# Candidate sums, a cast and row numbers made by GpSimd instead of VectorE in a two-layer decoder trunk

## The edit

GpSimd makes the 256 sums and the cast of the key numbers for groups 1 to 15 of each layer (`pair_keys`), and the row numbers (`number_rows`), each after a gather that is named by its place in the group. VectorE signals when the two top-16 lists are there, waits for the sums before the search over them, and signals when the picked key numbers are there. The split of the winners and the wait for the one-hot multiply come one dot later, and so does `spread_keys` among the gathers. Group 0 is chosen as before.

```diff
@@ GpSimd
+                def pair_keys(g):
+
+                    k3 = [P, TOPK, TOPK]
+                    pool.wait_ge(tops_found.sem, tops_found.upto(l, g))
+                    pool.tensor_tensor(cand.rearrange("p (i j) -> p i j", i=TOPK), topv[:, 0, :].unsqueeze(2).to_broadcast(k3),
+                                       topv[:, 1, :].unsqueeze(1).to_broadcast(k3), ALU.add)
+                    pool.tensor_copy(topif, topi)
+                    pool.drain().then_inc(cand_ready.sem, 1)
+
+                def number_rows(g):
+
+                    b, h = g // HEADS, g % HEADS
+                    ks = slice(h * TOPK, (h + 1) * TOPK)
+                    pool.wait_ge(keys_picked.sem, keys_picked.upto(l, g))
+                    pool.tensor_scalar(idxf, i12[:, b, 0, ks], float(NKEYS), layer_base[:, 0:1], ALU.mult, ALU.add)
+                    pool.drain()
+                    pool.tensor_tensor(idxf, idxf, i12[:, b, 1, ks], ALU.add)
+                    pool.drain()
+                    pool.tensor_copy(idx[:, b, ks], idxf).then_inc(idx_ready.sem, 1)
...
                 def rows_issued(r):
 
-                    if r % TOPK == (14 if r < TOPK else 13) and r // TOPK < GROUPS - 1:
-                        spread_keys(r // TOPK + 1)
+                    if r // TOPK < GROUPS - 1:
+                        if r % TOPK == (13 if r < TOPK else 12):
+                            pair_keys(r // TOPK + 1)
+                        if r % TOPK == (15 if r < TOPK else 14):
+                            spread_keys(r // TOPK + 1)
+                        if r % TOPK == 15:
+                            number_rows(r // TOPK + 1)
@@ VectorE, choose_second
                     d = dve.drain()
                     if g < HEADS:
                         d.then_inc(top_taken.sem, 1)
+                    if g > 0:
+                        dve.sem_inc(tops_found.sem, 1)
+                        return
                     dve.tensor_tensor(cand.rearrange("p (i j) -> p i j", i=TOPK), bc(topv[:, 0, :].unsqueeze(2), k3),
...
+                def pick_keys(g, ks=slice(0, TOPK)):
+
+                    dve.tensor_reduce(of_pairs(g, ks), chosen[:, :, ks], AX_X, ALU.add)
+                    return dve.drain()
+
                 def choose_rows(g, ks=slice(0, TOPK)):
 
-                    dve.tensor_reduce(of_pairs(g, ks), chosen[:, :, ks], AX_X, ALU.add)
-                    dve.drain()
+                    pick_keys(g, ks)
...
@@ VectorE, dots_between
                     choose_second(g + 1)
                     dots(g, [k + 2])
+                    dve.wait_ge(cand_ready.sem, cand_ready.upto(l, g + 1))
                     choose_pairs(g + 1)
+                    dots(g, [k + 3])
                     split_choice().then_inc(halves_ready.sem, 1)
-                    dots(g, [k + 3])
+                    dots(g, [k + 4])
                     dve.wait_ge(keys_spread.sem, keys_spread.upto(l, g + 1))
-                    dots(g, [k + 4])
-                    choose_rows(g + 1).then_inc(idx_ready.sem, 1)
+                    pick_keys(g + 1).then_inc(keys_picked.sem, 1)
```

More of the change, by code:

```diff
@@ L409, in trunk @@
         eight_ready = signal("eight_ready", 1)
+        tops_found = signal("tops_found", GROUPS - 1)
+        cand_ready = signal("cand_ready", GROUPS - 1)
         halves_ready = signal("halves_ready", GROUPS - 1)
+        keys_picked = signal("keys_picked", GROUPS - 1)
         keys_spread = signal("keys_spread", GROUPS - 1)
```

## What the kernel has to compute

```python
q = (xt @ w_query).reshape(t, 8, 2, 128)                  # t = 256 tokens
s1 = einsum('thd,hnd->thn', q[:, :, 0], sub_keys[0])      # 128 scores a half
s2 = einsum('thd,hnd->thn', q[:, :, 1], sub_keys[1])
v1, i1 = top_k(s1, 16)
v2, i2 = top_k(s2, 16)
cand = (v1[..., :, None] + v2[..., None, :]).reshape(t, 8, 256)
cidx = (i1[..., :, None] * 128 + i2[..., None, :]).reshape(t, 8, 256)
top_s, sel = top_k(cand, 16)
idx = take_along_axis(cidx, sel, axis=-1)
gate = softmax(top_s, axis=-1)
pre = einsum('td,thkd->thk', xb, expert_u[idx])           # rows of 2048 numbers
act = gelu(pre) * gate
y = einsum('thk,thkd->td', act, expert_v[idx])
```

## Baseline

| what | before |
|---|---|
| time, median of 3 runs | 3378.25 us (3377.93 to 3379.71) |
| time of the profiled execution | 3383.03 us, span 3381.2 us |
| VectorE (DVE) busy | 2646.6 us, 78% |
| TensorE (PE) busy | 2441.6 us, 72% |
| GpSimd (POOL) busy | 1229.1 us, 36% |
| the dots (line 2111) | 496 of 2284 ns, 1109.3 us |
| gathers from `expert_u` (line 1455) | 512, 978 ns each to issue, 500.8 us |
| share of the dots in the chain that ended last | 24% |

### Profiler output for the unedited kernel

One profiled execution on the slowest core, in us unless ns is written; L12 is line 12 of the kernel. 1 busy time (PEld: TensorE's weight loads), 2 busy tenths in 40 slices (PEclk: granted clock), 3 DMA queues, 4 the chain that ended last, 5 costly groups with the idle time before them and its releaser, 6 DMA issues.

```text
span 3381.2 us, 30476 instructions
## 1 busy us (share of the span) xinstructions
PE 2441.6 (72%) x10079; PEld 1663.5 (49%) x10079; DVE 2646.6 (78%) x3579; ACT 857.1 (25%) x1604; POOL 1229.1 (36%) x1058
## 2 busy tenths in 40 slices
PE   7999987702540099999989998976036401999998
PEld 7888876601330054444489787865013301544443
DVE  6776599998899985666667865999988999766665
ACT  5455400004780020000044554000057700200000
POOL 0000043334443335767500000433344433367775
PEclk9999998856765599999999999988567655999999
DMA  5445599999999979999945465999999999899998
GB/s 191 163 153 186 198 382 398 406 372 365 419 406 376 384 253 403 409 402 409 383 144 169 137 203 188 404 404 404 375 360 419 407 371 359 278 408 403 409 409 334
DMA packets 279678, 1119.50 MB, mean 331 GB/s; under 512 B 28696, under 2 KB 41184, under 8 KB 212960
## 3 DMA queue, kind: packets, MB, share of 16 engines
q0 software_dynamic: 147456, 805.37, 59.8%
q1 hardware_dynamic: 132064, 312.17, 25.6%
HBM read 1115.35 MB, written 2.10 MB: 330 GB/s over the span
## 4 chain that ended last, share of the span: by engine, by line
PE 50%; DVE 32%; DMA 8%; DVEq 4%; issue 4%; ACT 1%; POOL 1%; SPq 0%; POOLq 0%; ACTq 0%
PE PS L976 25%; DVE work L2111 24%; PE PS L600 18%; DMA work<-in_peer_u_dram,idx 6%; DVEq L1994 2%; PE PS L959 2%; PE PS L969 2%; DMA late<-in_peer_v_dram 1%; DVE gain L1995 1%; DVEq L2069 1%; DVE gain L1996 1%; DVE gain L2055 1%; DVE gain L1998 1%; DVE work L2068 1%; POOL work L1455 1%
## 5 line engine op out<-in xcount | busy, mean ns | idle before, releaser
L2111 DVE CUSTOM_DVE_ANT_0 work<-work,PS 128x2048 f32<-128x2048 f32 x496 | 1109.3, 2284 | 53.2 <-DMA work<-in_peer_u_dram,idx 38.7
L1455 POOL DMA_INDIRECT work<-in_peer_u_dram,idx x512 | 500.8, 978 | 1656.5 <-DVEq L2075 863.4
L1475 POOL DMA_INDIRECT late<-in_peer_v_dram,idx x344 | 460.7, 1339 | 269.6 <-DVEq L2179 128.5
L2178 DVE SCALAR_TENSOR_TENSOR xs<-late,pre,xs 128x1024 f32<-128x1024 f32 x296 | 380.4, 1285 | 226.4 <-DMA late<-in_peer_v_dram,idx 225.2
L946 PE MATMUL PS<-cst,pre 128*128 128x128 f32 x4 | 1.9, 475 | 565.5 <-DVEq L2159 565.5
L946 PEld LDWEIGHTS PS<-cst,pre 128*128 128x128 f32 x4 | 0.7, 182 | 566.7 <-DVEq L2159 566.7
L1475 POOL DMA_INDIRECT hn<-in_peer_v_dram,idx x168 | 229.3, 1365 | 136.2 <-issue 49.0
L600 PE MATMUL PS<-hi,hT_hi 128*128 128x512 f32 (+1 forms) x704 | 273.8, 389 | 2.3 <-DVE lo L1579 2.3
L600 PE MATMUL PS<-hi,hT_lo 128*128 128x512 f32 (+1 forms) x704 | 267.8, 380 | 0.0
L600 PE MATMUL PS<-lo,hT_hi 128*128 128x512 f32 (+1 forms) x704 | 267.6, 380 | 0.0
L976 PE MATMUL PS<-late 128*128 128x512 f32 x544 | 258.7, 599 | 6.4 <-DMA late<-in_peer_v_dram 6.4
(11 more groups left out here) (336 smaller groups left out, 4442.2 us busy)
## 6 DMA issues: line engine op xcount, KB each, us to landing
late<-in_peer_v_dram SPq DMA_DIRECT2D x144, 512.0 KB, 6.7
hn<-in_peer_v_dram SPq DMA_DIRECT2D x128, 512.0 KB, 6.7
raw<-in_w_in_dram SPq DMA_DIRECT2D x40, 1024.0 KB, 4.9
gain<-in_w_in_dram SPq DMA_DIRECT2D x38, 1024.0 KB, 4.9
raw<-in_w_out_dram SPq DMA_DIRECT2D x16, 1024.0 KB, 5.1
gain<-in_w_out_dram SPq DMA_DIRECT2D x16, 1024.0 KB, 5.2
work<-in_peer_query_dram SPq DMA_DIRECT2D x16, 512.0 KB, 7.2
query_raw<-in_peer_query_dram SPq DMA_DIRECT2D x8, 1024.0 KB, 10.7
```

The lines of the kernel that those rows point to most:

```text
L1455: pool.indirect_dma_start(out=urow[r % URING], out_offset=None, in_=experts, in_offset=bass.IndirectOffsetOnAxis(ap=idx[:, b, k:k + 1], ax ...
L1475: pool.indirect_dma_start(out=vrow[r % VRING], out_offset=None, in_=halves_v, in_offset=bass.IndirectOffsetOnAxis(ap=idx[:, b, k:k + 1], a ...
L2111: dve.tensor_tensor_reduce(u, u, h, 1.0, 0.0, ALU.mult, ALU.add, pre[:, b, r % PICKS:r % PICKS + 1]).then_inc(u_free.sem, 1)
L2178: dve.scalar_tensor_tensor(out=x, in0=vrow[r % VRING], scalar=pre[:, b, k:k + 1], in1=x, op0=ALU.mult, op1=ALU.add)
```

## Expected

VectorE was taken as the limit in part of the stage, the DMA engines in other parts. Of 35 us if all were kept, 2 x 6.5 x 1.15 = 15 us would remain, giving 3363 us, between 3349 and 3376.

## Timing with the edit

Change in run time: +9.8%.

The changed kernel takes 3711.35 us (median of 4, 3706.84 to 3714.01) against 3378.98 us before on the same chip (median of 4): the ratio is 1.0977, with a 95% interval of 1.0964 to 1.099, or 332 us more. The forecast was 3363 us.

A forecast was written before the change was run, and what follows sets the result against it.

The forecast's parts named there:

- waits on GpSimd would be small: GpSimd's 256 sums take near 0.7 us, due one dot (2.29 us) after the lists, so little waiting on it.
- a late row number first eats into the ring of six tiles: At GpSimd's gathers: a late row number first uses up tiles in the ring, so waits on GpSimd stay small.
- The other side: GpSimd's small operations cost 1.27 us each; 0.5 us net loss for each of 30 choices, 3393 us; slower had chance 0.09.
- What VectorE loses: VectorE's gaps before the next dot, 0.63 and 0.65 us a choice; less 0.1 us for signal and wait, about 1.15 us.
- The kept share: Choices that keep the gain where DMA engines are not full: 6 to 7 a layer, 15 us of 35 us.
- the stretches forecast as full: Choices of groups 1 to 5 and 9 to 12, roughly: DMA engines full, so the gain turns into waiting for gathers.

## Review

### Why the prediction was wrong

**The main cause.** GpSimd's drains, which the change put behind the moved operations, wait for the indirect gathers that GpSimd has in flight: those behind the sums lasted 11.6 us (median of 30) and ended 0.6 to 1.3 us after the last gather in flight had landed. With the three drains of a choice replaced by semaphores that the operations raise, and all moved work kept on GpSimd, the kernel took 3358.05 us instead of 3711.35: the drains are the whole loss of 332 us, and cover a gain of 21 us besides. VectorE waited 281.0 us in all for the signal behind the drain of the sums, 9.4 us for each of 30 choices.

**The step that failed** is the prediction's expectation that waits on GpSimd would be small, because its sums come well within the dot that covers them. The operations were costed; the drains behind them were put at nothing, without a reason given. The sums took 0.62 us (forecast near 0.7), the cast 0.21, the three steps of the row numbers 0.28, 0.22 and 0.20 us. In the choice whose rows were read, the sums and the cast were ready 1.6 us before the covering dot ended; the signal was not, as it hung on the drain, which returned 9.1 us after the cast.

**That a late row number first eats into the ring of six tiles** holds in part only. In the kernel before with nothing moved and one empty drain put on GpSimd in each choice, for which VectorE never waits, the 30 drains held GpSimd for some 199 us beyond its own work (236.8 us of records less 30 x 1.27 us for the multiplies ahead of them) and the time rose by 98 us: VectorE had tiles in the ring for part of the wait. But a drain holds back every gather, not one. All that is in flight lands while it waits, no byte of a gather moves for 3.5 to 5.0 us around its end (150 drains), and the ring has to be filled anew.

**The other side**, the prediction's case for a slower kernel, named the right engine and the wrong mechanism. It let GpSimd's small operations cost as much as its large one, 1.27 us, and put VectorE's wait for the sums at about 0.5 us, which led to 3393 us. The operations were cheap, and the wait was near twenty times as long.

**What VectorE loses** was right as a mechanism and close in size: 1.15 us a choice were forecast. Without the drains, where VectorE is the limit, the time from the first dot of one group to that of the next fell from 44.88 us (1047.55 to 1092.43) to 43.82 us (1038.87 to 1082.69); over the groups 12 to 14 of both layers it fell by 1.07 us on average.

**The kept share** was too low: 13 of 30 choices, 15 us, were forecast to keep the gain. Without the drains the kernel was 3379.26 - 3358.05 = 21 us faster, and by the first dots of the groups (one execution of each kernel) 20 us of that fall between the dots. The 12 choices that lay outside the stretches forecast as full (of groups 6 to 8 and 13 to 15 in each layer) kept 12.3 us. Those of groups 9 to 11 kept nothing on average, as forecast. Those of groups 1 to 5 and 12 were put at nothing, as the DMA engines fill those stretches, and kept 8.0 us. The DMA engines were as full there as forecast (1.01 during the dots of group 3, before), but VectorE was busy beside them for 43.46 of 45.60 us; what let these choices keep a part was not separated. This holds for the moved work alone; in the change as it was made no part of the gain shows in the time.

### What to carry to other kernels

On an engine that has indirect gathers in flight, order an operation and its consumer by a semaphore that the operation raises itself, and by none that hangs on a drain. When work is moved to another engine, price the instructions of order that move with it (drain, signal, wait) against what that engine has outstanding, not against its busy share: GpSimd was busy for 36% of the span before, and that told nothing of this wait. A long idle time put down to "issue" next to a drain is a place to look, and the DMA share in windows of 1 us shows what it waited for.

### What was not expected of the hardware

A drain on GpSimd lasted 0.3 us with no gather in flight (60 drains) and 2.2 to 14.8 us with one to seven gathers of up to 1 MB in flight (150 drains). Each of the 150 returned 0.1 to 1.3 us after the last of these gathers had signalled its landing, and 0.4 to 1.8 us after its last bytes had moved. Whether GpSimd's drain waits for the landing itself or for something that ends with it was not separated.
